# Five raw slots and 1024-column gate pieces in the second value half, and another order of the FFN's stages

## The chip, the cores and the metric

The kernel runs on all 8 cores of one Trainium2 chip. Every core holds the same weights and runs the same program on its own 64 prompt rows (with the prompt before them) and one stream of 16 rows. The metric is the device time of the slowest core in microseconds. Before the change the median of three runs is 961.2 us (957.54, 961.2 and 1019.75 us).

## What is computed

One layer of a streaming encoder. The reference, cut to its frame:

```python
def layer(x, ...):
    hm = rmsnorm(x, g_pre_mix)
    proj = hm @ w_in            # q and k (convolved), v, output gate og, li, lf, u
    # mLSTM over q, k, v with gates li, lf;  S5 state space over u
    out_a = (hn * sigmoid(og)).reshape(...)              # hn: normed mLSTM rows
    z = gelu(ys);  out_b = z * sigmoid(z @ w_glu + b_glu)
    mix = concatenate([out_a, out_b]) @ w_out
    x = x + rmsnorm(mix, g_post_mix)
    hf = rmsnorm(x, g_pre_ffn)
    ff = (silu(hf @ w_gate) * (hf @ w_up)) @ w_down
    x = x + rmsnorm(ff, g_post_ffn)
```

The model width is 2048, the FFN is 5632 wide, and everything is float32. A float32 product is made of three products of rounded parts: hi times hi, hi times the rest, the rest times hi.

## The kernel before

The weights come in 192 **units** of 2048 columns by 128 partitions (1 MB; 768 KB in the last FFN block). Each unit goes one way: SyncE loads it into a raw slot (L569), ScalarE copies a rounded part into a hi slot (L1165, two halves of 1024 columns), VectorE subtracts it in place, which leaves the rest in the raw slot as lo (L1570, two halves), and TensorE multiplies both parts. The semaphore `unit_done` counts the units that TensorE has finished. Units 0 to 11 are k and the S5 input, 12 to 31 the **value half** (v, q, output gate), 32 to 35 `w_glu`, 36 to 51 `w_out`, 52 to 191 the FFN.

Up to unit 31 there are three raw slots and two hi slots: unit n uses raw slot n % 3, and its load waits until `unit_done` is n - 2. A v unit holds TensorE for four tiles of 128 rows (48 products with 128 stationary columns, L692) and the stream (8 products, L702); a q or o unit needs 12 products (L673). From unit 20 on the order is v4 (20), o0, o4, v5 (23), o1, o5, v6 (26), o2, o6, v7 (29), o3, o7 (`VO_ORDER`). The load of v5, v6 or v7 waits for the v unit before it. Here o0 to o3 are the four row blocks of the gate's first 512 columns (PSUM bank 0), o4 to o7 those of its second (bank 7). `EARLY_LOADS` puts three of the `w_glu` loads between the loads of this half.

Side work runs between the tiles (`SIDE`): small products on TensorE, the mLSTM exponents, and the S5 states of the core's own rows, which VectorE and GpSimd advance step by step (L519 to L522, `own_step`). After unit 31 TensorE waits for all of those states (`own_states`, before L979).

From unit 32 on the ring is of raw slots in the order of use: ten at first, three more join (`RAW3_JOIN`), so that 13 loads can be under way or waiting in the FFN. A load waits for the unit that used its slot before. There are three hi slots.

The FFN has three blocks b of 4, 4 and 3 PSUM banks. Its stages stand in `FFN_ORDER`: gate b (16 units), up b (16), turn b, down b (16, 16 and 12), block after block. Gate and up use PSUM banks 4 to 7, down gathers in banks 0 to 3. After gate b ScalarE takes the Silu into `hid` (L1540). After up b VectorE multiplies (L2033), TensorE turns `hid` (L1114), ScalarE and VectorE split it into `h_hi` (L1527) and `h_lo` (L2038), and only then down b can begin. Every instruction list is written out by hand, and each engine works through its own in order.

Of the kernel before, what the change touches and what calls it, by code (L numbers as in the profile page):

```python
# [76 lines left out]
RAW3_PLACE = [5, 6, 7, 2, 0, 3, 1, 4, 8]  # L77
RAW3_AFTER = [U_V + 11, U_V + 14, U_V + 17, U_GLU - 2, U_GLU - 1, U_GLU - 1] + [U_GLU] * 4
EARLY_LOADS = {U_V + 13: U_GLU, U_V + 16: U_GLU + 1, U_V + 19: U_GLU + 2}
# [9 lines left out]
            ("v", 4), ("o", 0), ("o", 4), ("v", 5), ("o", 1), ("o", 5), ("v", 6), ("o", 2), ("o", 6),  # L89
            ("v", 7), ("o", 3), ("o", 7)]  # L90
# [34 lines left out]
FFN_ORDER = [(stage, b) for b in range(NFB) for stage in ("gate", "up", "turn", "down")]  # L125
# [34 lines left out]
def raw_slot(n):  # L160
    return n % RAW1 if n < U_GLU else RAW3_SLOT[n]
# [6 lines left out]
def raw_use(n):  # L168

    if n < U_GLU:  # L170
        return n // RAW1 + 1
    return sum(RAW3_SLOT[i] == RAW3_SLOT[n] for i in range(U_GLU, n + 1))


def build(nc, a, o):
# [49 lines left out]
    raw1 = [at(f"raw1_{s}", [P, UNIT], RING + 8 * KB * s) for s in range(RAW1)]  # L225
    lo1 = [at(f"lo1_{s}", [P, UNIT], RING + 8 * KB * s, F32R) for s in range(RAW1)]
# [129 lines left out]
    with ExitStack() as ctx:  # L356
# [6 lines left out]
        raw1_loaded = [sem(f"raw1_loaded{s}") for s in range(RAW1)]  # L363
# [83 lines left out]
        def unit_source(n):  # L447
# [6 lines left out]
            if n < U_GLU:  # L454
                kind, i = VO_ORDER[n - U_V]
                c, j = divmod(i, 4)
                return rows_of(w_in, 4 * P * j, {"v": COL_V, "o": COL_OG, "q": 0}[kind] + 512 * c), 4
# [85 lines left out]
        def _(sp):  # L543
            def load(n):

                src, k = unit_source(n)
                if RAW1 <= n < U_GLU:
                    sp.wait_ge(unit_done, n - RAW1 + 1)
# [61 lines left out]
            for n in range(U_S5 + 6, U_GLU):  # L610
                load(n)
                if n in EARLY_LOADS:
                    load(EARLY_LOADS[n])
            for n in range(U_GLU + len(EARLY_LOADS), U_FFN + 12):
                load(n)
# [13 lines left out]
        def _(pe):  # L629
# [36 lines left out]
            def row_unit(n, out, rows, cols, k0, first, last):  # L666

                w = parts_of(n)
                for k in range(4):
                    if k % 2 == 0:  # L670
                        pe.wait_ge(lo_ready, 2 * n + k // 2 + 1)
                    for wp, rp in PARTS:
                        m = pe.matmul(out, rows[rp][:, k0 + k, cols], w[wp][:, 512 * k:512 * (k + 1)],  # L673
                                      start=(first and k == 0 and wp == 0 and rp == 0),
                                      stop=(last and k == 3 and wp == 1))
                return m
# [270 lines left out]
            for i, (kind, u) in enumerate(VO_ORDER):  # L947
# [12 lines left out]
                else:  # L960
                    if j == 0:
                        pe.wait_ge(q_evac, 1) if c else after_side(pe, "inputs", 7)
                    row_unit(n, psum[0:TO, OWN_BANK[c], :], xt, slice(T0, T), 4 * j, j == 0, j == 3).then_inc(unit_done, 1)
# [140 lines left out]

            def first_gate_bank(c):
                pe.wait_ge(c_new, 1) if c < 2 else pe.wait_ge(ht_lo_ready, 4)

            for stage, b in FFN_ORDER:
                banks = 4 * b
                if stage == "turn":  # L1110
                    for c in range(BLOCK_BANKS[b]):
                        pe.wait_ge(h_ready, banks + c + 1)
                        for k in range(4):
                            m = pe.transpose(psum[:, 4 + c, TO * k:TO * (k + 1)],  # L1114
                                             hid[:, P * (4 * c + k):P * (4 * c + k + 1)], ident[0:TO, 0:TO])
                        m.then_inc(h_turned, 1)
# [8 lines left out]
                for n in range(FFN_FIRST[stage, b], FFN_FIRST[stage, b] + (KT if stage != "down" else 4 * BLOCK_BANKS[b])):  # L1125
                    k = FFN_UNIT[n][2]
                    if stage == "down":
                        if k % 4 == 0:
                            pe.wait_ge(h_lo_ready, banks + k // 4 + 1)
                        if b == 0 and k == 0:  # L1130
                            pe.wait_ge(cp_evac, 2)
# [9 lines left out]
                    m.then_inc(unit_done, 1)  # L1141


        @block.scalar
        def _(act):
# [375 lines left out]

            for stage, b in FFN_ORDER:
                banks = 4 * b
                if stage == "turn":
                    for c in range(BLOCK_BANKS[b]):
                        act.wait_ge(h_turned, banks + c + 1)
                        act.activation(h_hi[:, 4 * c:4 * c + 4, :],  # L1527
                                       psum[:, 4 + c, 0:4 * TO].rearrange("p (k n) -> p k n", k=4),
                                       ACT.Copy).then_inc(h_hi_ready, 1)
                    continue  # L1530
                if stage == "up":
                    first = FFN_FIRST["gate", b]
                    for c in range(BLOCK_BANKS[b]):
                        if c < BLOCK_BANKS[b] - 1:
                            act.wait_ge(banks_done, BANKS_DONE["gate", b] + c + 1)
                        else:
                            act.wait_ge(unit_done, first + KT)
# [4 lines left out]
                for n in range(FFN_FIRST[stage, b], FFN_FIRST[stage, b] + (KT if stage != "down" else 4 * BLOCK_BANKS[b])):  # L1542
                    act.wait_ge(unit_done, n)
                    if n + 2 < N_UNITS:
                        hi(n + 2)
                    if n == FFN_FIRST["down", NFB - 1]:

                        act.activation(stat[0:TO, 0, 4:5], ones[0:TO, :], ACT.Sqrt)
# [9 lines left out]
        def _(dve):  # L1558
# [476 lines left out]
            def hidden_lo(b, c):  # L2035
                dve.wait_ge(h_hi_ready, 4 * b + c + 1)
                tiles = slice(4 * c, 4 * c + 4)
                dve.tensor_tensor(h_lo[:, tiles, :], psum[:, 4 + c, 0:4 * TO].rearrange("p (k n) -> p k n", k=4),  # L2038
                                  h_hi[:, tiles, :].bitcast(F32), ALU.subtract).then_inc(h_lo_ready, 1)

            for stage, b in FFN_ORDER:
# [11 lines left out]
                for n in range(FFN_FIRST[stage, b], FFN_FIRST[stage, b] + (KT if stage != "down" else 4 * BLOCK_BANKS[b])):  # L2053
                    if n + 2 < N_UNITS and (stage != "up" or FFN_UNIT[n][2] < KT - 1):
                        lo(n + 2)

# [234 lines left out]
```

## Time and profile before

| | before |
|---|---|
| median of three runs | 961.2 us |
| profiled execution | 963.7 us |
| its span on the slowest core (core 0) | 961.9 us |
| spans of the eight cores | 941.6 to 961.9 us |
| TensorE busy, core 0 | 871.5 us (91%) |
| VectorE, ScalarE, GpSimd busy | 656.2, 506.3, 236.8 us |
| bytes read from HBM | 203.23 MB |

The times of one engine in a view are busy times; idle time counts only where it lies on the chain that ends last. A line of the chain of waits gives the start, the duration and what was waited for or worked on; the releaser behind an arrow is what ended an idle stretch.

### The profile page before, as it was taken

What the parts mean: (1) busy time and instruction counts of PE and PEld (TensorE: products, weight loads), DVE (VectorE), ACT (ScalarE), POOL (GpSimd) and SP (SyncE); (2) the same over time, 40 slices, a digit from 0 to 9 for tenths busy, and PEclk for the clock granted to TensorE, in tenths of its full rate; (3) what the DMA queues carried; (4) which work ended last, traced back from release to release, by engine and by line L of the source; (5) the groups of instructions that cost most, each with busy time, mean ns of one, the idle gap of its engine ahead of it and who ended that gap; (6) DMA issues with size and microseconds to landing.
All of it is one profiled execution on the core that took longest, in us unless ns stands there. A gap on an engine that the chain in (4) does not pass through costs nothing.

```text
span 961.9 us, 11634 instructions; the slowest of 8 cores (941.6 to 961.9 us)
## 1 busy us (share of the span) xinstructions
PE 871.5 (91%) x4512; PEld 626.4 (65%) x4512; DVE 656.2 (68%) x860; ACT 506.3 (53%) x666; POOL 236.8 (25%) x444
## 2 busy tenths in 40 slices
PE   1599999999979897879899989999999999998987
PEld 1377999889767675557546766566666666655654
DVE  1562487376216977537568588789888888877786
ACT  1542424244223442332686557876777776667664
POOL 0000494117974979880000100000000000000000
PEclk9699999999989998889899989999999999999989
DMA  9974227652252356743789979999999999999992
GB/s 143 178 83 135 45 44 72 61 66 67 48 85 89 87 128 157 175 123 108 299 277 343 315 245 327 337 347 339 326 347 344 331 335 348 339 323 342 341 380 77
DMA packets 56545, 205.80 MB, mean 214 GB/s; under 512 B 16041, under 2 KB 16245, under 8 KB 39642
## 3 DMA queue, kind: packets, MB, share of 16 engines
q1 hardware_dynamic: 55246, 199.84, 71.3%
q0 software_dynamic: 1056, 4.13, 1.8%
q10 hardware_dynamic: 188, 1.09, 0.3%
q8 instruction: 35, 0.57, 0.2%
q14 instruction: 20, 0.16, 0.1%
HBM read 203.23 MB, written 1.82 MB: 213 GB/s over the span
## 4 chain that ended last, share of the span: by engine, by line
PE 70%; DMA 15%; DVE 8%; ACT 4%; issue 1%; SPq 0%; DVEq 0%; ACTq 0%
PE psum L659 36%; PE psum L692 21%; DMA raw<-in_w_in 5%; DMA xrow<-in_x_rows 4%; PE psum L673 4%; DMA raw<-in_w_down 3%; DVE lo L1570 3%; DMA raw<-in_w_up 3%; PE psum L702 2%; ACT hi L1165 2%; DVE ud_lo L1707 1%; PE psum L747 1%; PE psum L738 1%; PE psum L756 1%; DVE ud_hi L1703 1%
## 5 line engine op out<-in xcount | busy, mean ns | idle before, releaser
L1570 DVE TENSOR_TENSOR lo<-raw,hi 128x1024 fp32r<-128x1024 f32 (+1 forms) x384 | 442.2, 1195 | 207.3 <-ACT hi L1165 206.6
L1165 ACT ACTIVATE hi<-raw 128x1024 fp32r<-128x1024 f32 (+1 forms) x384 | 371.1, 1016 | 217.5 <-PE psum L659 102.3
L692 PE MATMUL psum<-hi,xt_hi 128*128 128x512 f32 x320 | 138.3, 432 | 29.9 <-DVE lo L1570 21.0
L659 PE MATMUL psum<-hi,ht_hi 128*80 128x512 f32 x352 | 140.7, 400 | 6.5 <-ACT hid L1540 3.3
L659 PE MATMUL psum<-hi,ht_lo 128*80 128x512 f32 x352 | 139.9, 397 | 0.0
L659 PE MATMUL psum<-lo,ht_hi 128*80 128x512 f32 x352 | 139.7, 397 | 0.0
L692 PE MATMUL psum<-hi,xt_lo 128*128 128x512 f32 x320 | 132.8, 415 | 0.0
L692 PE MATMUL psum<-lo,xt_hi 128*128 128x512 f32 x320 | 131.6, 411 | 0.0
L692 PEld LDWEIGHTS psum<-hi,xt_hi 128*128 128x128 f32 x320 | 79.5, 248 | 42.6 <-DVE lo L1570 16.1
L692 PEld LDWEIGHTS psum<-lo,xt_hi 128*128 128x128 f32 x320 | 79.2, 247 | 9.6
L692 PEld LDWEIGHTS psum<-hi,xt_lo 128*128 128x128 f32 x320 | 79.6, 249 | 8.1
L659 PEld LDWEIGHTS psum<-hi,ht_hi 128*80 128x80 f32 x352 | 52.7, 150 | 39.8 <-ACT hid L1540 4.6
L659 PE MATMUL psum<-hi,h_hi 128*80 128x512 f32 x176 | 71.1, 404 | 3.1 <-DVE h_lo L2038 3.1
L659 PEld LDWEIGHTS psum<-lo,ht_hi 128*80 128x80 f32 x352 | 52.8, 150 | 29.8 <-issue 1.4
L659 PEld LDWEIGHTS psum<-hi,ht_lo 128*80 128x80 f32 x352 | 52.9, 150 | 28.8 <-issue 1.1
L659 PE MATMUL psum<-hi,h_lo 128*80 128x512 f32 x176 | 70.5, 400 | 0.0
L659 PE MATMUL psum<-lo,h_hi 128*80 128x512 f32 x176 | 70.4, 400 | 0.0
L659 PEld LDWEIGHTS psum<-hi,h_hi 128*80 128x80 f32 x176 | 26.8, 152 | 18.4 <-DVE h_lo L2038 3.6
L673 PE MATMUL psum<-hi,xt_hi 128*80 128x512 f32 (+1 forms) x80 | 33.0, 412 | 4.6 <-DVE lo L1570 4.6
L659 PEld LDWEIGHTS psum<-lo,h_hi 128*80 128x80 f32 x176 | 26.7, 152 | 15.2 <-issue 1.4
L659 PEld LDWEIGHTS psum<-hi,h_lo 128*80 128x80 f32 x176 | 26.8, 153 | 14.8 <-issue 1.1
L673 PE MATMUL psum<-lo,xt_hi 128*80 128x512 f32 (+1 forms) x80 | 32.1, 401 | 0.0
(394 smaller groups left out, 1095.3 us busy)
## 6 DMA issues: line engine op xcount, KB each, us to landing
raw<-in_w_down SPq DMA_DIRECT2D x44, 1024.0 KB, 28.0
raw<-in_w_in SPq DMA_DIRECT2D x32, 1024.0 KB, 10.8
raw<-in_w_gate SPq DMA_DIRECT2D x32, 1024.0 KB, 16.8
raw<-in_w_up SPq DMA_DIRECT2D x32, 1024.0 KB, 19.3
raw<-in_w_out SPq DMA_DIRECT2D x16, 1024.0 KB, 9.2
raw<-in_w_gate SPq DMA_DIRECT2D x16, 768.0 KB, 25.5
raw<-in_w_up SPq DMA_DIRECT2D x16, 768.0 KB, 25.1
xrow<-in_x_rows SPq DMA_DIRECT2D x4, 1024.0 KB, 32.1
```

The costliest lines, as they stand in the source:

```text
L659: m = pe.matmul(psum[0:TO, banks[c], :], row_tiles[rp][:, tile, :], w[wp][:, 512 * c:512 * (c + 1)], start=(first and wp == 0 and rp == 0) ...
L673: m = pe.matmul(out, rows[rp][:, k0 + k, cols], w[wp][:, 512 * k:512 * (k + 1)], start=(first and k == 0 and wp == 0 and rp == 0), stop=(l ...
L692: m = pe.matmul(psum[:, V_BANK[t], :], rows(rp, 4 * j + k, t), w[wp][:, 512 * k:512 * (k + 1)], start=(j == 0 and k == 0 and wp == 0 and r ...
L702: m = pe.matmul(psum[0:3 * DSEQ, V_BANK[PT], :], xs[:, 2 * j + k // 2, first:first + 3 * DSEQ], w[wp][:, 512 * k:512 * (k + 1)], start=(j ...
L738: m = pe.matmul(psum[:, OWN_BANK[h], 0:HALF], gate_parts[:, GP * k:GP * k + P], xt[rp][:, k, HALF * h:HALF * (h + 1)], start=(k == 0 and r ...
L747: m = pe.transpose(psum[:, r, P * q:P * (q + 1)], bpw[k % 2][:, r, q, :], ident[:])
L756: m = pe.matmul(psum[64 * b:64 * b + 64, 1, STEPS * g:STEPS * (g + 1)], u_row[i // 4][:, first:first + GI, :].rearrange("p i q -> p (i q)" ...
L1165: act.activation(hi_of(n)[:, half], raw_of(n)[:, half], ACT.Copy).then_inc(hi_ready, 1)
L1570: dve.tensor_tensor(lo_of(n)[:, half], raw_of(n)[:, half], hi_of(n)[:, half].bitcast(F32), ALU.subtract).then_inc(lo_ready, 1)
L1703: dve.tensor_copy(ud_hi[k % 2][rows, q, :], u_own[rows, k, :]).then_inc(ud_hi_ready, 1)
L1707: m = dve.tensor_tensor(ud_lo[k % 2][rows, q, :], u_own[rows, k, :], ud_hi[k % 2][rows, q, :].bitcast(F32), ALU.subtract)
```

## The change

**Value half.** Two raw slots are added, at the places of the transposed input `xt_hi` whose row blocks are no longer needed (`X_DEAD`). Unit 26 (v6) goes to the first as soon as `unit_done` is 23, unit 30 to the second when it is 26, unit 31 to the first again after v6. The output gate is cut in another way: a unit is now two row blocks by 1024 columns (DRAM rows of 4 KB where they had 2 KB), so o0 to o7 each add to both banks (`gate_unit`), and the order is v4, o0, o1, v5, o2, o3, v6, o4, o5, v7, o6, o7. `EARLY_LOADS` is gone: the first `w_glu` loads follow the load of unit 31, and their places are dealt out anew (`RAW3_PLACE`, `RAW3_AFTER`).

**FFN.** The stages stand in the order gate 0, up 0, gate 1, down 0, up 1, gate 2, down 1, up 2, turn 2, down 2. `hid` of blocks 0 and 1 is turned inside the next gate stage: four transposes after its units 2, 4, 6 and 8, into banks 0 to 3 for block 0 and into bank 7 for block 1. The Silu of a block follows its gate stage at once. The first unit of gate 1 and gate 2 waits for `h_ready` (the product in `hid`), no longer for `h_lo_ready`.

The core of the diff:

```diff
-RAW3_PLACE = [5, 6, 7, 2, 0, 3, 1, 4, 8]
-RAW3_AFTER = [U_V + 11, U_V + 14, U_V + 17, U_GLU - 2, U_GLU - 1, U_GLU - 1] + [U_GLU] * 4
-EARLY_LOADS = {U_V + 13: U_GLU, U_V + 16: U_GLU + 1, U_V + 19: U_GLU + 2}
+RAW3_PLACE = [2, 0, 7, 1, 6, 3, 5, 4, 8]
+RAW3_AFTER = [U_GLU - 4, U_GLU - 3, U_GLU - 3, U_GLU - 2, U_GLU - 1, U_GLU - 1] + [U_GLU] * 4
+RAW1_SLOT = [n % RAW1 for n in range(U_GLU)]
+RAW1_SLOT[26], RAW1_SLOT[30], RAW1_SLOT[31] = 3, 4, 3
+RAW1_SLOT[27], RAW1_SLOT[28], RAW1_SLOT[29] = 2, 0, 1
+X_DEAD = {26: 23, 30: 26}
...
-FFN_ORDER = [(stage, b) for b in range(NFB) for stage in ("gate", "up", "turn", "down")]
+FFN_ORDER = [("gate", 0), ("up", 0), ("gate", 1), ("down", 0), ("up", 1), ("gate", 2), ("down", 1),
+             ("up", 2), ("turn", 2), ("down", 2)]
+TURN_BANK = [[0, 1, 2, 3], [7, 7, 7, 7], [4, 5, 6]]
+TURN_AT = {2: 0, 4: 1, 6: 2, 8: 3}
...
+            def gate_unit(n, u):
+                w = parts_of(n)
+                for i in range(4):
+                    k, c = divmod(i, 2)
+                    if c == 0:
+                        pe.wait_ge(lo_ready, 2 * n + k + 1)
+                    for wp, rp in PARTS:
+                        m = pe.matmul(psum[0:TO, OWN_BANK[c], :], xt[rp][:, 2 * u + k, T0:T], ...
...
+            def turn_part(b, c):
+                pe.wait_ge(h_ready, 4 * b + c + 1)
+                if b == 0 and c == 2:
+                    pe.wait_ge(cp_evac, 2)
+                if b == 1 and c:
+                    pe.wait_ge(h_lo_ready, 4 * b + c)
+                for k in range(4):
+                    m = pe.transpose(psum[:, TURN_BANK[b][c], TO * k:TO * (k + 1)],
...
                 def gate_bank(c):
-                    pe.wait_ge(h_lo_ready, banks - 4 + c + 1)
+                    pe.wait_ge(h_ready, banks - 4 + c + 1)
...
+                    if stage == "gate" and b and k in TURN_AT:
+                        turn_part(b - 1, TURN_AT[k])
```

SyncE's list of loads in the second value half, from the load of unit 23 (v5) on. `raw1` are the raw slots of this half and `raw3` those of the ring after it. Before:

```order
L569 DMA raw1_2_76<-in_w_in 128x4x512
L569 DMA raw1_0_74<-in_w_in 128x4x512
L569 DMA raw1_1_75<-in_w_in 128x4x512
L569 DMA raw3_0_82<-in_w_glu 128x4x512
L569 DMA raw1_2_76<-in_w_in 128x4x512
L569 DMA raw1_0_74<-in_w_in 128x4x512
L569 DMA raw1_1_75<-in_w_in 128x4x512
L569 DMA raw3_1_83<-in_w_glu 128x4x512
L569 DMA raw1_2_76<-in_w_in 128x4x512
L569 DMA raw1_0_74<-in_w_in 128x4x512
L569 DMA raw1_1_75<-in_w_in 128x4x512
L569 DMA raw3_2_84<-in_w_glu 128x4x512
```

The same place of SyncE's list after the change, again from unit 23 on:

```order
L585 DMA raw1_2_76<-in_w_in 128x4x512
L585 DMA raw1_0_74<-in_w_in 128x2x1024
L585 DMA raw1_1_75<-in_w_in 128x2x1024
L585 DMA raw1_3_77<-in_w_in 128x4x512
L585 DMA raw1_2_76<-in_w_in 128x2x1024
L585 DMA raw1_0_74<-in_w_in 128x2x1024
L585 DMA raw1_1_75<-in_w_in 128x4x512
L585 DMA raw1_4_78<-in_w_in 128x2x1024
L585 DMA raw1_3_77<-in_w_in 128x2x1024
L585 DMA raw3_0_86<-in_w_glu 128x4x512
L585 DMA raw3_1_87<-in_w_glu 128x4x512
L585 DMA raw3_2_88<-in_w_glu 128x4x512
```

The fourth load is now v6 in slot 3, where a `w_glu` load stood, and the seventh is v7 in slot 1, whose last user is o3, two units before v6 ends; the `w_glu` loads moved behind all others of this half.

TensorE's list at the first turn of the hidden rows. `ht` are the FFN's input rows, `hid` the hidden ones, `h` those turned and split. Before, between the last products of up 0 and the first of down 0:

```order
L659 MATMUL psum<-hi_0_108,ht_hi 80x512
L659 MATMUL psum<-hi_0_108,ht_lo 80x512
L659 MATMUL psum<-lo_4_99,ht_hi 80x512
L1114 MATMUL psum<-ident,hid 128x80 x16
L659 MATMUL psum<-hi_1_109,h_hi 80x512
L659 MATMUL psum<-hi_1_109,h_lo 80x512
L659 MATMUL psum<-lo_5_100,h_hi 80x512
```

The first turn in TensorE's list after the change, behind the third unit of gate 1:

```order
L671 MATMUL psum<-hi_0_112,ht_hi 80x512
L671 MATMUL psum<-hi_0_112,ht_lo 80x512
L671 MATMUL psum<-lo_6_105,ht_hi 80x512
L1139 MATMUL psum<-ident,hid 128x80 x4
L671 MATMUL psum<-hi_1_113,ht_hi 80x512
L671 MATMUL psum<-hi_1_113,ht_lo 80x512
L671 MATMUL psum<-lo_7_106,ht_hi 80x512
```

The sixteen transposes in a row became four groups of four, with products of gate 1 on either side; what follows them no longer reads the turned rows.

## Rows read from the trace of the kernel before

**Rows 1.** Spans and granted TensorE clock, by core:

```profile
core 0: 961.9 us, clock 0.956
...
core 3: 960.8 us, clock 0.961
```

**Rows 2.** Chain of waits, core 0, value half (start us, duration us, what):

```profile
356.72 11.11 DMA raw<-in_w_in
...
386.24 10.07 DMA raw<-in_w_in
...
398.95 7.28 PE psum L692 x24
...
419.86 8.52 DMA raw<-in_w_in
...
430.76 5.49 PE psum L692 x12
...
438.06 2.85 PE psum L692 x12
...
442.84 5.77 PE psum L692 x24
```

**Rows 3.** Timeline of TensorE, core 0: first products of units 26, 29 [idle before]:

```profile
398.95 0.80 PE L692 MATMUL psum<-hi,xt_hi 128*128 128x512 f32 x1 [3.14 <-DVE lo L1570]
...
430.76 0.79 PE L692 MATMUL psum<-hi,xt_hi 128*128 128x512 f32 x1 [4.68 <-DVE lo L1570]
```

**Rows 4.** Timeline of TensorE, core 3: the same two places:

```profile
399.30 0.50 PE L692 MATMUL psum<-hi,xt_hi 128*128 128x512 f32 x1 [1.58 <-DVE lo L1570]
...
429.29 0.79 PE L692 MATMUL psum<-hi,xt_hi 128*128 128x512 f32 x1 [5.83 <-DVE lo L1570]
```

**Rows 5.** Instructions of line 520 on GpSimd (ns, shortest/median/longest):

```profile
L520 POOL TENSOR_TENSOR su_a<-su_a,own_tmp x16: 262/660/1532, 348.0 to 427.2; 128x180 f32<-128x180 f32 x8, 128x20 f32<-128x20 f32 x8
```

**Rows 6.** Timeline of GpSimd, core 0: the last instruction of its own states:

```profile
432.02 0.19 POOL L2216 COPY fin<-su_b 128x12 f32<-128x12 f32 x1
```

**Rows 7.** Busy time by stretch, core 0 (length and busy time in us):

```profile
core 0: us, PE busy (x) PEld busy (x) DVE busy (x) ACT busy (x) POOL busy (x), PEclk, DMA share, GB/s
575.00:908.00 333.00, 326.04 (x1413) 207.06 (x1412) 278.13 (x260) 240.56 (x264) 0.00 (x0) 0.99 1.00 338
908.00:943.00 35.00, 31.16 (x131) 19.59 (x130) 28.14 (x29) 24.23 (x28) 0.00 (x0) 0.90 0.94 349
395.80:456.40 60.60, 52.10 (x241) 38.37 (x240) 37.76 (x71) 19.86 (x36) 31.03 (x73) 0.89 0.48 138
```

**Rows 8.** Chain of waits, core 0, FFN:

```profile
658.79 99.83 PE psum L659 x432
758.64 28.83 DMA raw<-in_w_down
...
853.28 24.75 DMA raw<-in_w_up
...
878.57 32.81 PE psum L659 x135
...
918.74 33.88 PE psum L659 x135
```

**Rows 9.** Timeline of TensorE, core 0: turns 0 and 1, and the start of up 2:

```profile
656.25 1.50 PE L1114 MATMUL psum<-ident,hid 80*128 80x80 f32 x16
...
791.65 2.29 PE L1114 MATMUL psum<-ident,hid 80*128 80x80 f32 x16
794.98 0.72 PE L659 MATMUL psum<-hi,h_hi 128*80 128x512 f32 x1 [1.04 <-DVE h_lo L2038]
...
878.57 0.46 PE L659 MATMUL psum<-hi,ht_hi 128*80 128x512 f32 x1 [1.96 <-ACT hid L1540]
```

**Rows 10.** Waits of ScalarE, core 0, 780 to 912 us (total us, times, longest):

```profile
ACT hi L1165 <- DMA raw<-in_w_up: 7.0, 8, 2.1
```

**Rows 11.** The page's DMA issues (KB each, median us from issue to landing):

```profile
raw<-in_w_up SPq DMA_DIRECT2D x16, 768.0 KB, 25.1
```

More of the change, by code:

```diff
@@ L160, in raw_slot @@
 def raw_slot(n):
-    return n % RAW1 if n < U_GLU else RAW3_SLOT[n]
+    return RAW1_SLOT[n] if n < U_GLU else RAW3_SLOT[n]
 def hi_slot(n):
@@ L170, in raw_use @@
     if n < U_GLU:
-        return n // RAW1 + 1
+        return RAW1_SLOT[:n + 1].count(RAW1_SLOT[n])
     return sum(RAW3_SLOT[i] == RAW3_SLOT[n] for i in range(U_GLU, n + 1))
@@ L222, in build @@
     hid_sq = const("hid_sq", [TO, 4])
-    raw1 = [at(f"raw1_{s}", [P, UNIT], RING + 8 * KB * s) for s in range(RAW1)]
-    lo1 = [at(f"lo1_{s}", [P, UNIT], RING + 8 * KB * s, F32R) for s in range(RAW1)]
+    raw1_at = [RING + 8 * KB * place for place in (0, 1, 2, 5, 6)]
+    raw1 = [at(f"raw1_{s}", [P, UNIT], place) for s, place in enumerate(raw1_at)]
+    lo1 = [at(f"lo1_{s}", [P, UNIT], place, F32R) for s, place in enumerate(raw1_at)]
     hi1 = [at(f"hi1_{s}", [P, UNIT], RING + 8 * KB * (RAW1 + s), F32R) for s in range(HI1)]
@@ L360, in sem @@
             return ctx.enter_context(nc.semaphore(name))
-        raw1_loaded = [sem(f"raw1_loaded{s}") for s in range(RAW1)]
+        raw1_loaded = [sem(f"raw1_loaded{s}") for s in range(RAW1 + 2)]
         raw3_loaded = [sem(f"raw3_loaded{s}") for s in range(RAW3)]
@@ L546, in load @@
                 src, k = unit_source(n)
-                if RAW1 <= n < U_GLU:
-                    sp.wait_ge(unit_done, n - RAW1 + 1)
+                if n in X_DEAD:
+                    sp.wait_ge(unit_done, X_DEAD[n])
+                elif RAW1 <= n < U_GLU:
+                    before = max(i for i in range(n) if RAW1_SLOT[i] == RAW1_SLOT[n])
+                    sp.wait_ge(unit_done, before + 1)
                 elif U_GLU <= n < U_GLU + len(RAW3_AFTER):
@@ L609, in _ @@
             sp.dma_start(r_pad[:], a["pad_rows"]).then_inc(gates_loaded, 16)
[L610 to L614, printed above, removed]
+            for n in range(U_S5 + 6, U_FFN + 12):
                 load(n)
@@ L1525, in _ @@
                     for c in range(BLOCK_BANKS[b]):
[L1526 to L1529, printed above, removed]
+                        hidden_hi(b, c)
                     continue
-                if stage == "up":
-                    first = FFN_FIRST["gate", b]
+                for n in range(FFN_FIRST[stage, b], FFN_FIRST[stage, b] + (KT if stage != "down" else 4 * BLOCK_BANKS[b])):
+                    act.wait_ge(unit_done, n)
+                    if n + 2 < N_UNITS:
+                        hi(n + 2)
+                    if stage == "gate" and b and FFN_UNIT[n][2] - 1 in TURN_AT:
+                        hidden_hi(b - 1, TURN_AT[FFN_UNIT[n][2] - 1])
+                    if n == FFN_FIRST["down", NFB - 1]:
+                        act.activation(stat[0:TO, 0, 4:5], ones[0:TO, :], ACT.Sqrt)
+                if stage == "gate":
                     for c in range(BLOCK_BANKS[b]):
@@ L1536, in _ @@
                         else:
-                            act.wait_ge(unit_done, first + KT)
+                            act.wait_ge(unit_done, FFN_FIRST["gate", b] + KT)
                         if b:
@@ L1541, in _ @@
                                        ACT.Silu).then_inc(sg_ready, 1)
[L1542 to L1548, printed above, removed]
             for c in range(4):
@@ L2053, in _ @@
                 for n in range(FFN_FIRST[stage, b], FFN_FIRST[stage, b] + (KT if stage != "down" else 4 * BLOCK_BANKS[b])):
-                    if n + 2 < N_UNITS and (stage != "up" or FFN_UNIT[n][2] < KT - 1):
+                    k = FFN_UNIT[n][2]
+                    if (stage, k) == ("up", KT - 1):
+                        if b == NFB - 1:
+                            continue
+                        for c in range(BLOCK_BANKS[b]):
+                            hidden_bank(b, c)
+                    if n + 2 < N_UNITS:
                         lo(n + 2)
+                    if stage == "gate" and b and k - 1 in TURN_AT:
+                        hidden_lo(b - 1, TURN_AT[k - 1])
             dve.wait_ge(g_last_loaded, 16)
```

40 lines of the change are left out of this document (25 added, 15 removed).

## The prediction

> **What bounds the kernel now.** I read the spans of the cores first. Core 0 is the slowest with 961.9 us, and core 3 is 1.1 us behind it [rows 1]; what the change is worth is decided on such cores. The chain of waits comes next. In the second value half it alternates between TensorE and loads: the load of v5 is issued at 356.72 and takes 11.11 us, that of v6 at 386.24 takes 10.07, that of v7 at 419.86 takes 8.52 [rows 2]. Each is issued only when the v unit before it is done, because that unit holds its raw slot, and two gate units are too short to cover a load, a rounding and a subtraction. So TensorE stands idle 3.14 us before v6 and 4.68 us before v7 [rows 3]; on core 3 it is 1.58 and 5.83 us [rows 4].
>
> In the FFN the chain looks like TensorE work: 432 products in 99.83 us, which is 0.231 us each, so 2.77 us for a unit of 12 products and 2.08 for one of 9 [rows 8]. But it also holds loads of 28.83 and 24.75 us. The busy time by stretch tells why: from 575 to 908 us the DMA share is 1.00 and 338 GB/s arrive [rows 7]. A unit of 1.049 MB then takes 3.10 us to arrive and one of 0.786 MB 2.33 us, each more than TensorE needs for it. A load of the last up stage lands 25.1 us after its issue [rows 11], some ten arrival times of such a unit, so the queue always has work. In the first FFN blocks the ring's supply hides the difference; from 780 us ScalarE waits for loads, 7.0 us for those of `w_up` alone [rows 10]. The FFN is bound by the arrival of its weights until up 2, and by TensorE only behind the last turn, where down 2 takes 33.88 us [rows 8].
>
> **Value half, the loads.** v5 keeps slot 2 and its wait for v4: its load of 11.11 us [rows 2] stays, gain 0. The load behind it is cut in 4 KB rows; I count that as 0 as well.
>
> v6 gets a slot of its own. Its load is issued when o1 is done, where a `w_glu` load of the same size stood, and TensorE then still has all of v5, o2 and o3 to do, 80 products or 18.5 us, against the 10.07 us that the load took [rows 2]. The hi slot is free when o2 is done, one 2.77 us unit ahead. So the idle 3.14 us go. v7 goes to the slot of o3 and is issued when o3 is done, a whole v unit and two gate units ahead instead of none; the 4.68 us go [rows 3]. Its hi slot is free one unit ahead too.
>
> **Value half, the clock.** After each of the two idle stretches TensorE ran at the lower of its two levels (1.2 instead of 2.4 GHz) for a while. The 24 products after the first took 7.28 us, and 24 later ones 5.77, so 1.51 us; the 12 after the second took 5.49 and the next 12 took 2.85, so 2.64 us [rows 2]. If the engine stays busy this is saved; if small side products lower the clock anyway, it is 0. I take it in full, since the idle time is what stood right before each of them.
>
> Sum for core 0: 3.14 + 4.68 + 1.51 + 2.64 = 12.0 us, between 7.8 and 12.0. For core 3: 1.58 + 5.83 = 7.4, and since its v6 began at full clock (0.50 us for its first product against 0.80) but v7 not (0.79) [rows 3, 4], 2.64 for v7 alone: 10.1 us. The spans become 961.9 - 12.0 = 949.9 and 960.8 - 10.1 = 950.7 us; core 3 is then the slowest of the two.
>
> **What could be late next.** The moved `w_glu` loads now follow v7's, o6's and o7's; three of them are issued while v7's products are about to start, over 35 us before unit 32 needs the first, against about 10 us for a load [rows 2], so they cost 0. Without that cover each would cost up to a load. The states of the core's own rows must be complete when unit 31 is. GpSimd ends at 432.2 [rows 6], and TensorE, which is through with unit 31 at 456.4 (where the stretch of rows 7 is cut), would be at 456.4 - 12.0 = 444.4, so 12 us are left. VectorE ends its part with unit 31 as before, since its last steps follow products of v7 that move along with it. The wait behind unit 31 stays.
>
> **FFN.** The same 140 units are loaded. The turns of blocks 0 and 1 leave the place where TensorE had nothing else. What was lost there: turn 1 took 791.65 to 794.98, 3.33 us, of which 1.50 us of transposing (the length of turn 0) only moves; that leaves 1.83, and as much again at most for turn 0; and 1.96 us before up 2 [rows 9]. Together 5.6 us, and with about 1.6 us of low clock behind two of them (as for v6 above) 8.8 us. In a stretch bound by TensorE this would be the gain.
>
> Here I put it at 0. Up 2, turn 2 and down 2 stay last, and all that is loaded before them is the same bytes in another order, at a share of 1.00. TensorE gets to the end of the ring's supply earlier and then waits for each load, as it does now after 780 us. The last unit of up 2 lands no earlier relative to the start of the FFN, and turn 2 and down 2 follow as before. Cut from the old place, idle time comes back as many short waits. At the end of up 2 TensorE was less than 1 us behind the loads, which bounds the gain from above at about 1 us; below, four new groups of transposes between products in a stage with slack cost 0 to 1 us.
>
> The Trainium skill's page "HBM Reference" (Specifications) puts the share of one core, with its neighbour reading too, at about 358 GB/s. The rows show 338 at a full share. Even by the page's figure, a unit of 1.049 MB would take an estimated 2.93 us, more than a unit's products, so the FFN would still be bound by arrivals and the sum would not move.
>
> **Sum.** The slowest span falls by 961.9 - 950.7 = 11.2 us in this profiled execution (963.7 us as a whole, 1.8 outside of the span). The median of the three runs, 961.2 us, is 2.5 below that execution; I take the same difference off it: 950.0 us.
>
> **Rivals.**
>
> A: the FFN's joints do pay. If more arrives per microsecond than 338 GB/s as soon as TensorE frees slots earlier, the 8.8 us come on top: 950.0 - 8.8 = 941.2 us. For it: down 2's stretch shows 349 GB/s at a share of 0.94 [rows 7]. Against: the share of 1.00 over 333 us and landings 25.1 us after issue [rows 11]; slots were not what was missing.
>
> B: the idle time of the value half only moves. The two hi slots, ScalarE's table loads and VectorE's state steps all stand between a landed load and a product; if they take the place of the loads, only about half of 11.2 us comes: 955.6 us. For it: VectorE is busy 37.8 of 60.6 us there [rows 7] in a fixed order. Against: in all four stalls of rows 3 and 4 the subtraction began when its load had been rounded, so the load came last.
>
> C, on the other side: GpSimd's own states come last. VectorE's subtractions now follow each other more closely, and GpSimd's step L520 takes 660 ns as a rule and up to 1532 ns [rows 5]. This decides once its end slips by over 12 us, from 432.2 beyond 444.4; if its 31.0 us of work after 395.8 [rows 7] doubled, it would end at 463, and TensorE would go on 7 us later than now: 961.2 + 7 = 968 us. Against: GpSimd must slow down twofold and keep doing so, though VectorE's work is the same in sum. The Trainium skill's page "GPSIMD Engine Reference" (1. Specifications) says that GpSimd shares its SBUF interfaces with VectorE and contends with instructions that have two SBUF inputs, as these subtractions have. The spread of L520 fits that; it makes C possible, not likely.
>
> **How the numbers follow.** The forecast gets 0.75, A 0.10, B 0.12, C 0.03. The likeliest case alone spans 946 to 954: the clock terms fall away (core 3's 7.4 us give 953.8), or both cores gain 12 us and the median runs 3 us better. The range is 942 to 957: it takes in B with as much of spread, and leaves out C and most of A. A measurement of this kernel tells apart about 2%, 19 us, so the border is at 942.0. Faster by over 2% is most of A and a little of the forecast, 0.12; slower is C without its mild forms, 0.03; within 2% is the rest, 0.85.
>
> **What the profile of the changed kernel would show.** Right: no idle time before v6 and v7, their first products at 0.40 to 0.50 us, the idle time before v5 still there; GpSimd's last own-state copy ahead of unit 31; the FFN from its first product to its last as long as before within 2 us, with no gap at the old turns but more and earlier waits of ScalarE for loads, at a DMA share of 1.00 and about 338 GB/s. Wrong: a DMA rate of the FFN clearly above 338 GB/s, or an FFN some 9 us shorter (A); the stalls before v6 or v7 with VectorE or ScalarE as the cause though the load had landed (B); a wait before L979's successor for GpSimd (C). A load of v5 that takes other than 9 to 11 us would move the forecast by its difference.

## The result, and the profile after

The changed kernel takes 950.8 us (median of 6 runs, the lowest 946.65), beside 960.69 us for the kernel before: a ratio of 0.9889, 95% interval 0.9871 to 0.9906. The forecast was 950.0 us, within 942 to 957. Two of the six runs (989.83 and 1027.45 us) fell in a slower state that either kernel meets in some executions; ratios and their intervals here leave such runs out, medians do not.

The profiled execution has these spans. One core of each pair (0 and 1, 2 and 3, and so on) is 13 to 17 us ahead of the other, where it was 9 to 20 us before; the later ones, called slow here, decide:

```profile
core 1: 944.1 us, clock 0.973
core 2: 930.8 us, clock 0.977
core 3: 944.5 us, clock 0.971
core 4: 947.7 us, clock 0.974
...
core 6: 948.6 us, clock 0.970
core 7: 931.2 us, clock 0.970
```

What answers to [rows 2], the chain of waits of core 6 through the second value half:

```profile
357.14 14.29 DMA raw<-in_w_in
...
374.21 13.44 PE psum L717 x48
...
397.38 5.84 PE psum L717 x24
...
405.91 7.32 PE psum L717 x24
...
423.17 2.77 PE psum L717 x12
...
427.66 2.84 PE psum L717 x12
...
432.43 5.76 PE psum L717 x24
```

Only one load is left in it, that of v5. The first 24 products of v6 take 5.84 us where they took 7.28, the first 12 of v7 take 2.77 where they took 5.49. TensorE's timeline has no idle time before either, on any slow core. The granted clock over the start of v6 was 0.78 on core 0 of the kernel before (398.9 to 406.3 us) and is 1.00 here (397.3 to 403.3); over the start of v7 it was 0.50 (430.7 to 436.3) and is 1.00 (423.1 to 426.1). Before v5 there is idle time, first on core 0 of the kernel before, then on core 6 now:

```profile
370.65 0.80 PE L692 MATMUL psum<-hi,xt_hi 128*128 128x512 f32 x1 [5.59 <-DVE lo L1570]
```

```profile
374.21 0.79 PE L717 MATMUL psum<-hi,xt_hi 128*128 128x512 f32 x1 [9.03 <-DVE lo L1610]
```

Over the four slow cores the mean went from 3.8 to 7.6 us. GpSimd ended its own states at 436.71, when it had ended at 432.2 [rows 6] (first its last instruction, then the group of [rows 5]):

```profile
436.51 0.20 POOL L2264 COPY fin<-su_b 128x12 f32<-128x12 f32 x1
```

```profile
L535 POOL TENSOR_TENSOR su_a<-su_a,own_tmp x16: 261/648/1545, 349.5 to 434.4; 128x180 f32<-128x180 f32 x8, 128x20 f32<-128x20 f32 x8
```

The median of such a group (648 ns now, 660 before) says little, since it lies between two shapes: most of the wide steps take some 700 ns, most of the narrow ones some 265. Of the eight wide ones of this line, one took over 1 us on core 0 before and three do on core 6 now. Taken together, the 128 instructions of GpSimd's own states take longer (length of the stretch, busy time of GpSimd in them, clock, DMA share, GB/s; core 0 before, then core 6 now):

```profile
330.00:445.00 115.00, 71.07 (x128) 0.90 0.53 133
```

```profile
330.00:445.00 115.00, 77.22 (x128) 0.94 0.50 142
```

It is 71.1 to 72.6 us on the slow cores before and 76.6 to 77.7 now, about 5 us more for the same work.

The stretches of core 6 that answer to [rows 7] (length, busy time of each engine, granted clock, DMA share, GB/s):

```profile
575.00:885.00 310.00, 304.04 (x1326) 191.54 (x1325) 260.06 (x243) 225.15 (x248) 0.00 (x0) 1.00 1.00 340
```

and the FFN in its chain, with two loads in it as in [rows 8], and its last turn, which stayed as it was:

```profile
670.74 74.49 PE psum L671 x324
745.25 28.84 DMA raw<-in_w_gate
...
803.16 30.20 DMA raw<-in_w_down
...
905.22 34.05 PE psum L671 x135
```

```profile
902.49 1.69 PE L1139 MATMUL psum<-ident,hid 80*128 80x80 f32 x12 [2.78 <-DVE hid L2073]
905.22 0.71 PE L671 MATMUL psum<-hi,h_hi 128*80 128x512 f32 x1 [1.04 <-DVE h_lo L2078]
```

From its first product to its last the FFN lasted 388.1 to 389.2 us on the slow cores; it was 391.2 to 391.9 us in the trace of before.

**Where the time went.** From the issue of v5's load to the first product of the GLU it was 114.6 us on core 0 before (356.72 to 471.28) and is 103.7 us on core 6 now (357.14 to 460.87), so 10.8 us less. The parts: 7.8 us of idle time before v6 and v7 and 4.2 us of low clock behind it are gone, v5 is waited for 3.4 us longer, and the gate units of the stretch are waited for 1.1 us less (3.5 against 4.6 us in all). That is 9.7 us; 1.1 us are spread over stretches too short to name. The FFN took a further 2.7 us less in this pair of traces (between the means of the slow cores), which is looked into below.

### The profile page after: what moved, and what is told of

Same layout as the page of the kernel before. It is cut to its first block, busy times and chain, and to the rows that moved or that the text cites. A ratio compares the mean times of both kernels' runs of the same rounds, so it can differ in the third digit from the quotient of the medians.

```text
span 948.6 us, 11637 instructions; the slowest of 8 cores (930.8 to 948.6 us)
## 1 busy us (share of the span) xinstructions
PE 865.9 (91%) x4512; PEld 621.0 (65%) x4512; DVE 656.9 (69%) x860; ACT 505.8 (53%) x666; POOL 239.5 (25%) x444
## 4 chain that ended last, share of the span: by engine, by line
PE 70%; DMA 14%; DVE 9%; ACT 5%; issue 2%; SPq 0%; DVEq 0%; ACTq 0%
PE psum L671 34%; PE psum L717 21%; DMA xrow<-in_x_rows 4%; PE psum L685 4%; DMA raw<-in_w_in 4%; DVE lo L1610 3%; DMA raw<-in_w_down 3%; DMA raw<-in_w_gate 3%; ACT hi L1201 2%; PE psum L727 2%; DVE ud_lo L1747 1%; PE psum L772 1%; PE psum L763 1%; DVE ud_hi L1743 1%; PE psum L781 1%
## 5 line engine op out<-in xcount | busy, mean ns | idle before, releaser
L717 PEld LDWEIGHTS psum<-hi,xt_hi 128*128 128x128 f32 x320 | 78.8, 246 | 37.3 <-DVE lo L1610 11.2
L717 PEld LDWEIGHTS psum<-lo,xt_hi 128*128 128x128 f32 x320 | 78.5, 245 | 9.3
L671 PE MATMUL psum<-hi,ot_hi 128*80 128x512 f32 x64 | 26.6, 416 | 5.5 <-DVE lo L1610 5.2
L502 POOL TENSOR_TENSOR bpw<-lbp,bbar 128x256 f32<-128x256 f32 x16 | 15.2, 968 | 56.5 <-PE psum L772 43.8
## 6 DMA issues: line engine op xcount, KB each, us to landing
raw<-in_w_gate SPq DMA_DIRECT2D x32, 1024.0 KB, 15.3
```

The source lines that it names most:

```text
L502: m = eng.tensor_tensor(out.rearrange("p n (b i q) -> p b n i q", b=2, q=4)[:, b], lam, matrix[:, x, pairs, :].unsqueeze(3).to_broadcast(s ...
L671: m = pe.matmul(psum[0:TO, banks[c], :], row_tiles[rp][:, tile, :], w[wp][:, 512 * c:512 * (c + 1)], start=(first and wp == 0 and rp == 0) ...
L717: m = pe.matmul(psum[:, V_BANK[t], :], rows(rp, 4 * j + k, t), w[wp][:, 512 * k:512 * (k + 1)], start=(j == 0 and k == 0 and wp == 0 and r ...
```

## The experiments

Ratios are to the kernel before, timed in turns on the same chip.

### Which half of the change does it

`e1_value_half` is the kernel with the whole value half of the change (slots, X_DEAD, VO_ORDER, 1024-column pieces, RAW3 tables) and the FFN of before. Against the changed kernel its stage order is the old line again:

```diff
+FFN_ORDER = [(stage, b) for b in range(NFB) for stage in ("gate", "up", "turn", "down")]
```

> The value half of the changed kernel (five raw slots, 1024-column gate pieces, the w_glu loads behind) with the FFN's stages in their old order. Theory 1, the FFN's order is worth the 2.7 us by which its 391.4 us became 388.7 on the slow cores: here the FFN lasts 391.4 us again and the time is 950.8 + 2.7 = 953.5 us. Theory 2, the order is worth nothing, as forecast, and the FFN is shorter since its first loads are issued 1.6 us earlier relative to it (53.7 us ahead of it and not 52.1) or since the cores stand otherwise to each other: the FFN lasts 388 to 389 us here too, and the time is 951 us.

`e2_ffn_order` has it the other way round: the old value half, the new FFN_ORDER with `turn_part` and TURN_AT.

> Only the FFN's stages are moved; the value half is that of before. Theory 1 (the order pays in itself): the FFN lasts 388 to 389 us, the time is 960.7 - 2.7 = 958.0 us. Theory 2 (it is worth 0 as long as weights arrive at 338 GB/s): FFN 391.4 us, time 960.7 us. The 8.8 us of a stretch that TensorE bounds would give 952 us.

| kernel | ratio to before | 95% interval | FFN, slow cores, us |
|---|---|---|---|
| value half alone | 0.9885 | 0.9872 to 0.9899 | 391.7 to 392.7 |
| FFN order alone | 1.0003 | 0.9994 to 1.0013 | 391.7 to 392.5 |
| both (first measurement) | 0.9889 | 0.9871 to 0.9906 | 388.1 to 389.2 |

The value half gives all, and the FFN's order gives nothing: the interval of 1.0003 leaves it at most 0.6 us of gain and 1.3 us of loss. But then the 2.7 us by which the FFN had been shorter needed another cause. Both kernels were run again as they are, on one chip:

> The changed kernel again, beside the kernel before on the same chip. The FFN order alone made no difference and the value half alone gave all of it (0.9885 against 0.9889 for both), so the FFN here should last as long as that of the kernel before on this chip, within 1 us on the slow cores, if the 2.7 us between the two first traces were the chip's or the day's; it lasts 2 to 3 us less if the two parts of the change only pay together.

> The kernel before, for its own trace on the same chip: its FFN from first to last product, slow cores against the slow cores of the changed kernel. Same length within 1 us: the FFN order is worth nothing. 2 to 3 us longer: it pays only with the new value half.

The changed kernel had a ratio of 0.9865 (0.9848 to 0.9883). Its FFN lasted 389.7, 391.6, 393.8 and 394.7 us on the four slow cores, that of the kernel before 391.9, 392.2, 392.4 and 392.6. The means are 392.5 and 392.3. The stretches say the same (core 1 of before first, then core 5 of the changed kernel):

```profile
575.00:885.00 310.00, 303.12 (x1310) 192.92 (x1309) 258.98 (x239) 223.10 (x243) 0.00 (x0) 0.98 0.99 337
```

```profile
575.00:885.00 310.00, 301.69 (x1310) 188.44 (x1309) 257.18 (x241) 222.23 (x244) 0.00 (x0) 1.00 1.00 338
```

The weights arrive at 337 and 338 GB/s here, and they did at 340 in the first trace of the changed kernel. In an FFN bound by arrivals, 0.6% of 391 us is an estimated 2.3 us. So the first difference was one between executions, not one of the order, and the rate of arrival would account for most of it; of the 13.3 us between the two first profiled spans only the value half's are the change's. What set the rate of an execution is not known.

The idle time did move as forecast. Between 575 and 780 us ScalarE waited for no load on core 0 of the kernel before, and for 6.0 us in all on core 6 of the changed one.

### What the FFN's joints are worth when TensorE bounds

The forecast had put them at 8.8 us, and left them out only because arrivals bound the stage. To see them, both kernels got a fourth product per pair, low part by low part, so that a unit takes longer to multiply than to arrive:

```diff
+                parts = PARTS + ((1, 1),) * (n >= U_FFN)
-                    for wp, rp in PARTS:
+                    for wp, rp in parts:
```

> The kernel before, in whose FFN each product of a high and a low part is followed by that of the two low parts, so that a unit has 16 (12) products instead of 12 (9): about 3.70 (2.77) us of TensorE against 3.10 (2.33) us of arrival. The FFN is bound by TensorE. It adds a small term to the result and is run for its time alone. FFN from first to last product: about 140 units and the joints, 4/3 of the product time of 375 us, so some 500 us and 9 us for the joints.

> The changed kernel with the same fourth product. If the order is worth its joints wherever TensorE bounds, as the forecast reckons, the FFN is 7 to 9 us shorter here than in the same kernel with the old order. If it is as long within 1 us, the joints were never worth anything, and the forecast was right for a wrong reason.

In one profiled execution of each, the FFN lasted 495.9 to 498.8 us on the slow cores with the old order, and 493.2 to 493.6 with the new one: 3.3 us between the means. That is less than half of the 7 to 9 us expected, and not nothing. One core stands apart, core 5 with 498.8 us, whose granted clock was 0.97 behind the last turn (1000 to 1060 us); without it the difference is 2.7 us. The old order's joint, core 1:

```profile
862.91 1.51 PE L1115 MATMUL psum<-ident,hid 80*128 80x80 f32 x16
865.45 0.45 PE L660 MATMUL psum<-hi,h_hi 128*80 128x512 f32 x1 [1.04 <-DVE h_lo L2039]
```

With the new order, no idle time is left at those two places. Each was 1.04 us (the wait for VectorE's subtraction), and the product behind it took 0.45 us, the short form: TensorE's clock had not fallen. The same core's clock is granted in full over the stretch of both turns, as it is on core 0 of the kernel with the new order:

```profile
575.00:1000.00 425.00, 422.51 (x1855) 271.68 (x1854) 277.43 (x258) 238.79 (x261) 0.00 (x0) 1.00 0.83 278
```

So the mechanism is right: the same order gains where TensorE bounds, and nothing where arrivals do. But its size had been read from turns in which TensorE had already been held up by loads: when loads are early, turn 1 takes 2.54 us (862.91 to 865.45) where it took 3.33, and of the 1.96 us before up 2 [rows 9] nothing is left. So 8.8 us for rival A was more than these joints hold; about 3 us is what they gave here.

### Why v5's load got longer

On the slow cores v5's load took 10.2 to 11.2 us before and 11.5 to 14.5 us after, in the same slot, issued at the same time. In the three other traces with the old value half it took 9.5 to 12.3 us, and in three others with the new one 10.9 to 14.7, so the ranges overlap at their ends. On the other cores, called fast here, it took 8.6 to 9.3 us in both first traces.

> The changed kernel, in which the queue waits until v5's load has landed before it issues that of unit 24. Theory A, v5's load took 14.3 us (11.1 before) because the core's own loads of units 24 to 26, in flight beside it, share the bandwidth with it: it takes about 8 us, as v4's load does with nothing behind it (7.8 to 7.9), the idle time before v5 falls from 9.0 to about 3 us, and the time is 950.8 - 6 = 944.8 us, some 2 us less if the slow clock behind the stall goes too. Theory B, the neighbouring core takes the bandwidth: v5's load stays at 11 to 14 us and the time at 948 to 951 us. What could go wrong: units 24 and 25 now land 8 us and more after v5; TensorE has all of v5 (13 us) to do by then, so nothing is to come of it.

```diff
+                if n == U_V + 12:
+                    sp.wait_ge(raw_loaded(n - 1), 16 * raw_use(n - 1))
```

It took 8.5 to 9.2 us on every core, as theory A had it. The ratio is 0.9854 (0.9841 to 0.9868). On core 3, from the chain and from the timeline:

```profile
358.21 8.82 DMA raw<-in_w_in
```

```profile
369.67 0.79 PE L719 MATMUL psum<-hi,xt_hi 128*128 128x512 f32 x1 [3.44 <-DVE lo L1612]
```

The stall is 5.6 us shorter than on core 6 of the changed kernel. But the time is 951.5 us, where 944.8 had been expected, and only about 3 us less than that of the value half alone, timed on the same chip (954.2 us). The traces of these two show where the rest is. On the slow cores TensorE reaches the states' products 5.2 us earlier on average, but the last of them moves by only 3.3 us (446.1 to 442.9), and that one decides. The wait delays the loads of the neighbour as well, so this run does not say whose loads had been in the way. Row size can be taken apart from it:

> The changed kernel, in which the load of each gate unit is issued as two loads of 512 columns, so in rows of 2 KB in place of 4 KB; order, slots and products are the same. Theory A1, loads in flight take turns row by row, so that one with 4 KB rows gets twice the share of one with 2 KB rows: v5's load goes back to about 11 us, the idle time before v5 from 9.0 to about 5.6 us, and the time is 950.8 - 3.3 = 947.5 us. Theory A2, only the number of bytes in flight behind it counts, or theory B, the neighbour's loads: v5's load stays at 12 to 14.5 us and the time at 951 us. Gate units that are alone in flight take 9 us instead of 5.6, which is hidden but for the first one behind v4 (0 to 1 us).

```diff
+                for c in range(parts_loaded(n)):
+                    cols = slice(512 * c, 512 * (c + 1)) if parts_loaded(n) == 2 else slice(0, dst.shape[-1])
+                    sp.dma_start(dst[:, :, cols], src[:, :, cols]).then_inc(raw_loaded(n), 16)
```

v5's load took 11.9 to 15.1 us on the slow cores, and the ratio is 0.9886 (0.9870 to 0.9902), that of the value half alone. The 4 KB rows are not the cause; theory A1 falls. Next, the neighbour:

> The changed kernel with the load of v6 issued one unit later in the order (when v5 is done, not when o1 is), so that no core of a pair has it in flight while the other loads v5. What is asked is only how long v5's load takes on the slow cores, and not the time, which gets worse by a stall before v6 (about 5 us). If the load of v6 on the neighbouring core is what made v5's load 12 to 14.5 us long (11 in the kernel before), it falls to 11 us or less; if only the core's own load of unit 24 behind it counts, it stays at 12 to 14.5.

```diff
-X_DEAD = {26: 23, 30: 26}
+X_DEAD = {26: 24, 30: 26}
```

v5's load took 8.2 to 9.4 us on the slow cores, though the core's own load of unit 24 was in flight behind it as in the changed kernel. On core 3:

```profile
356.33 9.35 DMA raw<-in_w_in
...
381.80 14.55 DMA raw<-in_w_in
```

The second row is the load of v6, which is now waited for and makes the whole slower (956.1 us in one run). The edit also delays the core's own v6, but in the changed kernel that is issued 8.5 to 8.8 us behind v5's load, and the slow stretch begins earlier. From 358 to 365 us, before it, core 6 of the changed kernel received this, and core 3 of this run the second line:

```profile
DMA packets 305, 0.62 MB, mean 89 GB/s; under 512 B 0, under 2 KB 0, under 8 KB 305
```

```profile
DMA packets 518, 1.07 MB, mean 153 GB/s; under 512 B 12, under 2 KB 12, under 8 KB 518
```

What the core and its neighbour have in flight in these 7 us differs mainly by the neighbour's v6. Together with the run that held the queue back, this says that it takes both: the core's own unit 24 and the neighbour's v6. The fast cores always load v5 with their own units behind it, while the slow neighbour waits between two loads: 8.6 to 9.3 us. With the queue held back, core 3 loaded v5 while its fast neighbour, core 2, loaded units 24 to 26 (issued at 358.9, 359.5 and 359.9): 8.82 us. Only a slow core of the changed kernel has both at once: its own unit 24 behind v5's load (issued at 355.4 to 357.1), and the neighbour's v6, issued at 356.4 to 357.6 and 13.4 to 15.3 us in flight. By what mechanism the two slow it down no run shows. Why the load of `w_glu` that stood there before cost less (11 us, not 14) was not tried and stays open.

### Versions that go further

If the stall before v5 is what is left, v5 should be loaded a v unit ahead like v6 and v7.

> The changed kernel with the value half in the order v4, o0, v5, o1, v6, o2, v7, o3 to o7, so that each v unit's load is issued a whole v unit ahead (v5's when q3 is done, in slot 1; v6's in slot 0 when o0 is; v7's in the dead block of xt when o1 is). The small products of the side tasks stay with the v units that they stood in, and VectorE's and ScalarE's programs follow them. If the stall before v5 is the load alone (9.0 us on core 6, and the slow clock of the 10 products behind it, about 2 us), the first product of the GLU comes 9 to 11 us earlier, and the time is 940 to 942 us where the changed kernel has 950.8. Rival 1: the five gate units at the end need 1.049 MB each 2.77 us, which the queue does not bring (rows of this trace: 2.5 to 3.1 us from one landing to the next), and 2 to 4 us come back there: 943 to 945 us. Rival 2: GpSimd's and VectorE's own states (GpSimd ended at 436.7, unit 31 at about 446) become the last thing before the states' products: 945 to 948 us.

Cut to its core, against the changed kernel:

```diff
+            ("v", 4), ("o", 0), ("v", 5), ("o", 1), ("v", 6), ("o", 2), ("v", 7), ("o", 3), ("o", 4),
+            ("o", 5), ("o", 6), ("o", 7)]
+RAW1_SLOT[20:] = [2, 0, 1, 2, 0, 1, 3, 2, 0, 1, 3, 4]
+X_DEAD = {26: 24, 31: 28}
```

Its ratio is 0.9872 (0.9855 to 0.9890), beside 0.9865 (0.9848 to 0.9883) for the changed kernel on the same chip: no gain. The forecast of 9 us was wrong. The stall before v5 fell to 2.4 us on core 3 and no longer waited for a load, but one before v7 rose behind VectorE's steps, and o6 and o7, whose loads could go out only when v7 was done, came 2.8 and 3.4 us late. Idle time on core 3, and the load of o7:

```profile
360.76 0.50 PE L716 MATMUL psum<-hi,xt_hi 128*128 128x512 f32 x1 [2.41 <-DVE lo L1609]
...
404.81 0.50 PE L716 MATMUL psum<-hi,xt_hi 128*128 128x512 f32 x1 [2.23 <-DVE lo L1609]
```

```profile
426.36 12.72 DMA raw<-in_w_in
```

> The order v4, o0, v5, o1, v6, o2, o3, v7, o4 to o7. Putting the v units right behind each other (the run before) brought nothing over the changed kernel: idle time before v5 fell to 2.4 us, but o6 and o7, whose loads could only be issued when v7 was done, took 9.1 and 12.7 us and cost 2.8 and 3.4 us. Here o3 stands ahead of v7, so that the loads of all four gate units behind v7 are issued before v7 begins; and two steps of VectorE's own states, which stood ahead of the subtractions of v5 and of v7 and were what v5 (2.4 us) and v7 (2.2 us) waited for, stand behind them. If the stalls were what holds this stretch, the idle time from 340 to 446 us falls from some 12 us on a slow core to 3 or 4, and the low clock behind it goes too: 8 to 11 us less than the changed kernel on the same chip, 942 to 945 us where that has 953. Rival 1: GpSimd's own states, which ended at 436.7 us in the changed kernel, or the last of VectorE's come last: 945 to 949 us. Rival 2: the loads that used to be spread collide in front of v7 and its own load comes late: 950 us.

Cut to its core, against the run before:

```diff
-            ("v", 4), ("o", 0), ("v", 5), ("o", 1), ("v", 6), ("o", 2), ("v", 7), ("o", 3), ("o", 4),
+            ("v", 4), ("o", 0), ("v", 5), ("o", 1), ("v", 6), ("o", 2), ("o", 3), ("v", 7), ("o", 4),
-X_DEAD = {26: 24, 31: 28}
+X_DEAD = {27: 24, 31: 27}
-            own_steps(2, 3)
+            own_steps(1, 3)
```

The ratio is 0.9848 (0.9834 to 0.9861), 951.3 us, where 942 to 945 had been expected. No stall over 1 us waits for a load any more. VectorE is what comes late, at two places of core 3:

```profile
386.67 0.50 PE L716 MATMUL psum<-hi,xt_hi 128*128 128x512 f32 x1 [4.12 <-DVE lo L1609]
...
444.79 2.54 PE L1004 MATMUL psum<-su_a,cdiag 128*32 128x80 f32 x86 [2.52 <-DVE own_tmp_v L1923]
```

Both are steps of the own states that I had moved there myself, one group ahead of v6's subtraction and one behind the last. The last run places them in VectorE's own gaps.

> The order v4, o0, v5, o1, v6, o2, o3, v7, o4 to o7 as in the run before, with VectorE's steps of its own states placed anew. There no load was waited for any more, but TensorE stood idle 4.1 us before v6, since two steps (7.3 us) stood ahead of v6's subtraction, and 2.5 us behind unit 31, since four small steps (4.2 us) stood behind the last subtraction. Here step 1 goes to where VectorE waited for the rounding of o1 (2.9 us), step 6 to where it waited for that of o4 (4.0 us), and only one small step is left for the end. If VectorE's order is now all that is left: idle time before v6 under 1 us, behind unit 31 under 1 us, 5 to 6 us less than that run, so a ratio of about 0.979 to the kernel before (945 us where that has 966). Rival: GpSimd's own states, which ended at 441.4 us there with unit 31 at 442.3, come last and hold the end at 2 us, and 3 to 4 us are gained: ratio 0.981 to 0.982.

Cut to its core, again against the run before:

```diff
+            lo(22)
+            own_steps(1, 2)
...
-            own_steps(1, 3)
+            own_steps(2, 3)
...
+            own_steps(6, 7)
+            lo(28)
...
-            own_steps(8, 12)
+            own_steps(8, 15)
```

The ratio is 0.9801 (0.9782 to 0.9820), with a profiled run of 946.5 us. By the ratios this is 6 to 8 us less than the changed kernel (0.9865 and 0.9889), which was timed on other chips, and the best of all that were run. Whether it reaches 2% against the kernel before is open, as the interval holds 0.98. The stall before v6 is 0.87 us on core 5 (a turn inside v5 now waits 1.58 us for VectorE). The one behind unit 31 grew from 2.52 to 3.75 us, and changed its cause:

```profile
437.10 2.23 PE L1004 MATMUL psum<-su_a,cdiag 128*32 128x80 f32 x60 [3.75 <-POOL fin L2265]
```

```profile
436.85 0.19 POOL L2265 COPY fin<-su_b 128x12 f32<-128x12 f32 x1
```

This is the rival of this run, and rival C of the forecast: GpSimd ended at 437.04 here and at 436.71 in the changed kernel, so it stayed where it was while TensorE moved ahead of it. Against the kernel before it is slower: its 128 instructions take 77.5 to 78.5 us here, 71.1 to 72.6 on the slow cores there. The same limit was already in reach when the queue was held back, where GpSimd ended at 439.56 on core 4 and the states' products began at 439.66, with VectorE's last step at the same time. Moving part of its pairs to VectorE was not tried.

## Why the prediction was right, and where it was not

- **v6 and v7 no longer wait.** Right. 3.14 and 4.68 us on core 0 went to nothing on all four slow cores. The low clock behind them went too, at the sizes taken from [rows 2]: 7.28 - 5.84 = 1.44 us for 1.51, and 5.49 - 2.77 = 2.72 for 2.64. The granted clock at both places, 1.00, says the same; behind the 9.03 us before v5 it was 0.61 (374.2 to 380.0 us). The length of the idle time does not by itself give the price, nor does the first product: behind 4.12 us, in the version with the v units early, the first product took 0.50 us, and the fourth to the tenth 0.63.
- **"v5 keeps slot 2 and its wait for v4: its load of 11.11 us stays, gain 0."** This step failed. The load took 11.5 to 14.5 us on slow cores, a loss of 3.4 us of idle time from core 0 to core 6, and of 3.8 us between the means of the slow cores. I had asked whether the 4 KB rows behind it would cost something (they don't), but not which new loads would be in flight on the neighbour while the slower core loads v5. The change moves v6's load to just there, and taking it away brought v5's load back to 8.2 to 9.4 us. The last sentence of the forecast had said that such a load would move it by the difference.
- **The `w_glu` loads, VectorE's end.** Right: nothing waits for either. In the changed kernel 0.39 us stand between unit 31 and the states' products, as in the kernel before.
- **GpSimd's 12 us.** They were 9.7 us on core 6 (436.71 against 446.40, where the states' products begin) and 6.5 to 7.6 on the other slow cores. Rival C needed GpSimd to take twice as long and got about 5 us on 72, so it was rightly small for this change. But its direction was right, and the forecast had put it at nothing: the 5 us cost this kernel none of its time, and in the run with placed steps GpSimd's end is what TensorE waits for. The 660 ns given there as the rule is the median of two shapes.
- **The FFN at 0.** Right, and within 1.3 us of it by the run of the order alone. The sign that I had named, the same length within 2 us, would have said the opposite in the first pair of traces (2.7 us); the repeat on one chip showed no such difference. The reason given was right as well, as the kernels with a fourth product show. The 8.8 us beside it were mis-sized: 3.3 us, of which 1.04 us at each of two turns, and none of low clock at them.
- **The sum.** The slowest span was to be 950.7 us (core 3) and is 948.6 (core 6), the median was to be 950.0 and is 950.8. From the 949.9 us forecast for core 0, misses stand against each other: v5's longer load (+3.4 us), and the gate units' shorter waits, scattered idle time and this execution's faster arrivals (-1.1, -1.1 and -2.7 us), which gives 948.4. That the median lies within 1 us is in part luck.
- **Rival B** (the idle time only moves) did not happen for v6 and v7, but it describes well what happened when I tried to go further: in three versions the stall changed its place or its cause each time, from loads to VectorE to GpSimd. Within the changed kernel, too, part of the stalls' gain went to a longer stall before v5.

## What to carry to other kernels

A load that the change does not touch can still change its length: list what is in flight beside it, on its own core and on the neighbour, before and after. Take the price of a joint from a place where nothing else is late; read in a stretch bound by transfers it holds the waits of those transfers too. Compare an engine's instructions shape by shape, or by their total: a median over two shapes hid that GpSimd had become 7% slower. And measure a stage's length with both kernels on one chip before giving a difference under 1% to the change.

## What the runs showed of the hardware that was not expected

- Loads of the same 1 MB differ by what they fetch. v5's, with nothing of its own behind it and a quiet neighbour, took 8.6 us (cores 1 and 5 of the run with the queue held back). The gate unit o0 took 5.5 to 6.1 us in rows of 4 KB, and 5.8 to 7.2 us when the same stretches came in two loads with rows of 2 KB; in the kernel before, in 2 KB rows of another layout, 5.9 to 8.0. What sets the v units apart was not tried.
- A load on one core of a pair took 8.2 to 9.4 us with only its own or only the neighbour's loads beside it (slow cores of the two runs above, fast cores of the changed kernel), and 11.5 to 14.5 us with its own next unit and the neighbour's v6 at once.
- The arrival rate in the FFN, at a DMA share of 1.00, was 337 to 339 GB/s on all cores of three executions and 340 to 341 on all cores of a fourth, for the same bytes.
- The same 128 instructions of GpSimd's own states took 71.1 to 72.6 us on the slow cores of the kernel before, and 76.6 to 77.7 in the changed kernel, where VectorE's subtractions follow each other more closely. The Trainium skill's page "GPSIMD Engine Reference" (1. Specifications) lets GpSimd contend with VectorE's two-input instructions; the totals agree with that. That it is the cause here was not tested by a run of its own.
